# Retention states of the samples: increments in four row strips and four banks, token products as two wide ones

**Profiler page.** The page is one execution under the profiler, slowest core; times in us unless marked ns, Lnnn a source line. Parts: engine busy times, 40 slices in busy tenths (PEclk is TensorE's granted clock), DMA queues, the critical chain, the costliest instruction groups (busy, mean ns, idle before and its releaser), DMA issues.

```text
span 1434.5 us, 13764 instructions
## 1 busy us (share of the span) xinstructions
PE 1167.1 (81%) x4760; PEld 555.9 (39%) x4761; DVE 434.7 (30%) x876; ACT 186.8 (13%) x378; POOL 195.2 (14%) x306
## 2 busy tenths in 40 slices
PE   5994666947779998749999999998994877899880
PEld 4642343433223333234364554544444323333330
DVE  0499443441001111162332432324035001111115
ACT  1012232101111111111100111011001111111110
POOL 1394100120000100001102111121001100010000
PEclk9997676959889999969999999999995888999995
DMA  9601370348999989762554626534025599998943
GB/s 341 227 1 45 116 293 30 140 170 321 391 412 372 374 347 375 267 228 88 191 191 138 220 82 220 191 132 176 29 117 205 211 412 401 406 364 321 376 172 112
DMA packets 81640, 330.01 MB, mean 230 GB/s; under 512 B 7111, under 2 KB 16263, under 8 KB 73269
## 3 DMA queue, kind: packets, MB, share of 16 engines
q1 hardware_dynamic: 60205, 262.32, 47.2%
q0 software_dynamic: 16512, 53.19, 10.6%
q10 hardware_dynamic: 4880, 13.93, 2.9%
HBM read 299.84 MB, written 35.23 MB: 234 GB/s over the span
## 4 chain that ended last, share of the span: by engine, by line
PE 64%; DMA 15%; DVE 13%; issue 3%; ACT 2%; POOL 1%; SPq 1%; ACTq 0%; POOLq 0%; DVEq 0%
PE ps L1556 16%; PE ps L1641 12%; DMA ring<-in_w_e_up_dram 11%; PE ps L1580 7%; DVE scratch L1294 5%; PE ps L1960 4%; PE ps L1860 4%; PE ps L1887 3%; PE ps L1679 2%; PE ps L1873 2%; PE ps L1825 2%; DMA y_rows<-scratch 2%; DMA ring<-in_w_in_a_dram 1%; PE ps L1878 1%; POOL scratch L754 1%
## 5 line engine op out<-in xcount | busy, mean ns | idle before, releaser
L1556 PE MATMUL ps<-ring,scratch 128*64 128x512 f32 x1280 | 313.8, 647 | 84.1 <-DMA ring<-in_w_e_up_dram 61.5
L1556 PEld LDWEIGHTS ps<-ring,scratch 128*64 128x64 f32 x1280 | 110.6, 149 | 257.8 <-issue 257.2
L1641 PE MATMUL ps<-xT,ring 128*128 128x320 f32 x640 | 189.1, 457 | 4.3 <-DMA ring<-in_w_in_a_dram 3.5
L1204 DVE SCALAR_TENSOR_TENSOR scratch<-scratch,ps 64x512 f32<-64x512 f32 x40 | 29.9, 747 | 414.4 <-ACT scratch L813 414.4
L1641 PEld LDWEIGHTS ps<-xT,ring 128*128 128x128 f32 x640 | 127.8, 202 | 66.9 <-issue 22.6
L1580 PE MATMUL ps<-ring,scratch 128*64 128x512 f32 x640 | 145.1, 592 | 2.3 <-ACT scratch L817 2.3
L1580 PEld LDWEIGHTS ps<-ring,scratch 128*64 128x64 f32 x640 | 52.8, 137 | 85.8 <-issue 85.8
L1452 DVE SCALAR_TENSOR_TENSOR scratch<-scratch,ps 128x512 f32<-128x512 f32 x64 | 44.0, 687 | 138.3 <-PE ps L1887 131.2
L1294 DVE SCALAR_TENSOR_TENSOR scratch<-scratch 128x256 f32<-128x256 f32 x120 | 75.6, 705 | 0.0
L813 ACT ACTIVATE scratch<-ps 64x512 f32<-64x512 f32 x40 | 23.7, 593 | 371.8 <-PE ps L1556 371.8
L1960 PE MATMUL ps<-ring,scratch 128*128 128x512 f32 x128 | 57.6, 612 | 1.0 <-issue 1.0
(11 more groups left out here) (301 smaller groups left out, 1080.5 us busy)
## 6 DMA issues: line engine op xcount, KB each, us to landing
ring<-in_w_e_gate_dram SPq DMA_DIRECT2D x32, 2048.0 KB, 12.8
ring<-in_w_e_up_dram SPq DMA_DIRECT2D x32, 2048.0 KB, 17.4
ring<-in_w_e_down_dram SPq DMA_DIRECT2D x32, 2048.0 KB, 10.0
scratch<-in_state_ret_dram POOLq DMA_DIRECT2D x32, 512.0 KB, 5.7
ring<-in_w_in_c_dram SPq DMA_DIRECT2D x8, 2048.0 KB, 12.5
out_ret_sample_dram<-scratch POOLq DMA_DIRECT2D x32, 512.0 KB, 4.3
ring<-in_w_in_a_dram SPq DMA_DIRECT2D x5, 2048.0 KB, 21.6
ring<-in_w_in_c_dram SPq DMA_DIRECT2D x8, 1024.0 KB, 8.8
```

The costliest lines, as they stand in the source:

```text
L1204: dve.scalar_tensor_tensor(hid[HALF[hf], :], sg[HALF[hf], :], tabf[HALF[hf], bass.ds(i, 1), 2], ps[HALF[hf], B_GU + hf, :], ALU.mult, ALU. ...
L1556: ins = pe.matmul(ps[HALF[hf if j else 1 - hf], B_GU + hf, :], xgT[:, k, HALF[hf]], ring[:, slot + j, k * D_FF:(k + 1) * D_FF], start=k == ...
L1641: ins = pe.matmul(bank(j)[:, 0:TOK], w[:, k, k0:k0 + P], xT[:, k, :], start=k == 0, stop=k == KD - 1)
```

**Old kernel.**

| | us |
|---|---|
| median of 3 runs | 1446.97 |
| the runs | 1429.8, 1448.68, 1446.97 |
| the profiled execution | 1436.33 |
| its span | 1434.5 |
| TensorE busy | 1167.1 (81%) |
| VectorE busy | 434.7 (30%) |
| ScalarE busy | 186.8 (13%) |
| GpSimd busy | 195.2 (14%) |
| mean granted TensorE clock | 0.879 of full |

**Computes.**

```python
def _retention(q, k, v, s0):
    ...
    def step(s, inp):
        qc, kc, vc = inp
        sc = jnp.einsum('bihd,bjhd->bhij', qc, kc) * d_intra
        o = jnp.einsum('bhij,bjhe->bihe', sc, vc) + jnp.einsum('bihd,bhde->bihe', qc * q_dec[:, :, None], s)
        s = s * c_dec[:, None, None] + jnp.einsum('bjhd,bjhe->bhde', kc * k_dec[:, :, None], vc)
        return s, o
```

**Modification.** The samples' tokens lie on both halves of the partitions. Their values are copied and summed on 128 partitions (rows 64 to 127 hold what rows 0 to 63 hold). Their keys go to a tile `kds` of 128 x 128, half c of the 256 key columns on partition half c, and `kdm` is masked in one instruction per pair on 128 partitions by 128 columns. The four increments of a pair thus start from four different 32-row strips (64c + 32j), and since the banks 3 to 6 are now shared in rotation by increments, S1, S2, gate blocks and the second chunk's values, they stand in four different banks.

The token products are one wide product per output bank: DVE writes the decayed scores into `scp`, in which each sequence's 8 columns stand at the place of its strip and the other columns stay zero, the first four sequences of the order on partition half 0 and the others on half 1. Two products of 64 rows by 128 columns open the two output banks; the state products add to them. The two memsets and `os_zero` are gone.

```diff
@@ planner @@
-                for name, b in ((("sc", h), 5), (("kd", h, 0), 0), (("kd", h, 1), 2), (("gg", h, 0), 6),
-                                (("o", h, 2), 1), (("o", h, 3), 7), (("o", h, 0), 0), (("v", h, 1), 2), (("gg", h, 1), 6),
-                                (("o", h, 1), 2), (("gg", h, 2), 6), (("gg", h, 3), 6)):
+                for name, b in ((("sc", h), 5), (("kd", h, 0), 0), (("kd", h, 1), 2),
+                                (("o", h, 2), 1), (("o", h, 3), 7), (("o", h, 0), 0), (("o", h, 1), 2)):
                     plan(name, b)
...
-                for n, name in enumerate(new_states(0) + both("S1") + new_states(1) + new_states(2) + both("S2") + new_states(3)):
-                    plan(name, 3 + n % 3)
+                shared = [("gg", h, 0)] + new_states(0) + both("S1") + [("v", h, 1)] + new_states(1) + [("gg", h, 1)]
+                shared += new_states(2) + both("S2") + [("gg", h, 2)] + new_states(3) + [("gg", h, 3)]
+                for n, name in enumerate(shared):
+                    plan(name, 3 + (3 + n) % 4)
@@ GpSimd @@
-                kd_src = kd[0:64, 2, :]
                 for m in range(4):
-                    pool.tensor_scalar(kdm[0:64, m, :], kd_src, own[0:64, m:m + 1], None, ALU.mult).then_inc(S["kdm_set"], 1)
+                    pool.tensor_scalar(kdm[:, m, :], kds, own[:, m:m + 1], None, ALU.mult).then_inc(S["kdm_set"], 1)
@@ ScalarE @@
-                act.activation(vh[0:64, 2, :], bank(("v", h, 2))[0:64, :], ACT.Copy).then_inc(S["v_half"], 1)
+                act.activation(vh[:, 2, :], bank(("v", h, 2)), ACT.Copy).then_inc(S["v_half"], 1)
...
-                act.activation(kd[0:64, 2, :], bank(("kd", h, 1))[0:64, 0:256], ACT.Copy, scale=kdec[0:64, 2, h:h + 1]).then_inc(read(("kd", h, 1)), 1)
+                for c in range(2):
+                    ins = act.activation(kds[HALF[c], :], bank(("kd", h, 1))[0:64, c * P:c * P + P], ACT.Copy, scale=kdec[0:64, 2, h:h + 1])
+                ins.then_inc(read(("kd", h, 1)), 1)
@@ VectorE @@
+            dve.memset(scp, 0.0)
...
-                dve.tensor_tensor(vh[0:64, 2, :], vh[0:64, 2, :], bank(("v", h, 2))[64:128, :], ALU.add).then_inc(read(("v", h, 2)), 1)
+                for i in range(2):
+                    ins = dve.tensor_tensor(vh[HALF[i], 2, :], vh[HALF[i], 2, :], bank(("v", h, 2))[HALF[1 - i], :], ALU.add)
+                ins.then_inc(read(("v", h, 2)), 1)
...
-                dve.tensor_tensor(sc[0:64, 256:320], b[0:64, 256:320], sdec[0:64, h, :], ALU.mult).then_inc(read(("sc", h)), 1)
-
-                for t in (2, 3):
-                    claim(dve, ("o", h, t))
-                    dve.memset(bank(("o", h, t)), 0.0).then_inc(S["os_zero"], 1)
+                bs = b[0:64, 256:320].rearrange("p (v b t) -> p b v t", v=2, b=4)
+                ds = sdec[0:64, h, :].rearrange("p (v b t) -> p b v t", v=2, b=4)
+                for q in range(2):
+                    to = scp[HALF[q], :].rearrange("p (u v r) -> p u v r", u=2, v=2)[:, :, :, 0:8]
+                    ins = dve.tensor_tensor(to, bs[:, 2 * q:2 * q + 2], ds[:, 2 * q:2 * q + 2], ALU.mult)
+                ins.then_inc(read(("sc", h)), 1)
@@ TensorE, sample_pair @@
-                            pe.matmul(bank(("o", h, 2 + p // 4))[32 * (p % 4):32 * (p % 4) + 8, :],
-                                      qd[:, c, P + b * 8:P + b * 8 + 8], s0b[:, n % S0_RING, c, :], start=c == 0, stop=False)
-                    for j in range(2):
-                        p = 2 * m + j
-                        b = SEQ_ORDER[p]
-                        ins = pe.matmul(bank(("o", h, 2 + p // 4))[32 * (p % 4):32 * (p % 4) + 8, :],
-                                        sc[0:64, 256 + b * 8:256 + b * 8 + 8], vh[0:64, 2, :], start=False, stop=True)
+                            ins = pe.matmul(bank(("o", h, 2 + p // 4))[32 * (p % 4):32 * (p % 4) + 8, :],
+                                            qd[:, c, P + b * 8:P + b * 8 + 8], s0b[:, n % S0_RING, c, :], start=False, stop=c == 1)
...
-                            rows32 = slice(32 * j, 32 * j + 32)
+                            rows32 = slice(64 * c + 32 * j, 64 * c + 32 * j + 32)
                             claim(pe, job)
-                            pe.matmul(bank(job), kdm[rows32, m, c * P:c * P + P], vh[rows32, 2, :], start=True, stop=True).then_inc(full(job), 1)
+                            pe.matmul(bank(job), kdm[rows32, m, :], vh[rows32, 2, :], start=True, stop=True).then_inc(full(job), 1)
@@ TensorE, before the first pair of a head @@
-                pe.wait_ge(S["os_zero"], 2 * (h + 1))
+                for q in range(2):
+                    claim(pe, ("o", h, 2 + q))
+                    pe.matmul(bank(("o", h, 2 + q)), scp[HALF[q], :], vh[HALF[q], 2, :], start=True, stop=False)
                 pe.wait_ge(S["kdm_set"], 4 * (h + 1))
```

More of the change, by code:

```diff
@@ L144, in host_tables @@
     own = np.zeros((P, 4))
-    own[:64] = i[:, None] % 32 // 8 == np.arange(4)[None]
+    own[:64] = own[64:] = i[:, None] % 32 // 8 == np.arange(4)[None]
     put(tbc, TBC, "own", own)
@@ L215, in build @@
         C = carve(("q", 2 * TOK), ("k", 2 * TOK), ("qd", 2 * (TOK - P)), ("v", 3 * DV_C), ("g", 16 * TOK),
-                  ("kd", 3 * DK_C), ("kdm", 4 * TOK), ("sc", 2 * P + 64), ("S", 2 * DV_C), ("o", 4 * DV_C),
+                  ("kd", 2 * DK_C + P), ("kdm", 4 * TOK), ("sc", 2 * P), ("scp", P), ("S", 2 * DV_C), ("o", 4 * DV_C),
                   ("s0", S0_RING * 2 * DV_C), ("tbc", TBC_W), ("small", 64),
@@ L385, in build @@
                  QB_set SS_bias ps_done ao_zero ao_read_k att_ss att_std att_done ao_done u_out tbc_in
-                 qk_rot kdm_set os_zero on_var on_std sn_done S2_done S2_out g_done ln_in ln_var
+                 qk_rot kdm_set on_var on_std sn_done S2_done S2_out g_done ln_in ln_var
                  ln_std x_done x_kept pick_set tok_full tok_set lgs_ready lg_exp mask_ready entry_set entries rows_in plan_ready v_half
@@ L440, in build @@
         gT = C["g"].rearrange("p (k t) -> p k t", k=16)
-        kd = C["kd"].rearrange("p (t d) -> p t d", t=3)
-        kdm = C["kdm"][:, 0:4 * DK_C].rearrange("p (m d) -> p m d", m=4)
-        sc = C["sc"]
+        kd = C["kd"][:, 0:2 * DK_C].rearrange("p (t d) -> p t d", t=2)
+        kds = C["kd"][:, 2 * DK_C:]
+        kdm = C["kdm"][:, 0:4 * P].rearrange("p (m d) -> p m d", m=4)
+        sc, scp = C["sc"], C["scp"]
         St = C["S"].rearrange("p (c e) -> p c e", c=2)
```

**Estimate beforehand.** TensorE was taken to bound the kernel (64% of the chain), busy 362.5 of the retention stage's 370.4 us. Terms of -44.9 us took the profiled 1436.3 to 1391.4; +5.3 towards the median gave 1397 us, range 1380 to 1422.

**After the run.** Change in run time: -3.7%.

The changed kernel takes 1386.2 us (median of four runs, 1385.0 to 1388.2) against 1441.7 before; the ratio is 0.9625 with a 95% interval of 0.9551 to 0.9699. Forecast were 1397 us and a range of 1380 to 1422. The profiled execution took 1385.6 us, 50.7 less than the one before.

What follows compares the result with a forecast made beforehand.

Steps and rivals of the forecast that it cites:

- Increments: Retention stage: 12 of 16 pairs fall from 2.95 to 1.90 us, four to 1.0; -20.4 us.
- the account of the strips: Increments: with four row strips and four banks, all four products make one round, taken as 1.0 us.
- rival C: Increments: four row strips do not run together; two at a time 1400 us, in turn 1428; chance 6%.
- Token products: Retention stage: 16 x 0.96 us leave, two wide products per head add 4.0; net -11.4 us.
- Masked keys: Retention stage: TensorE's wait on GpSimd goes, -2.9 us; GpSimd's instructions taken at half their price.
- The clock: Retention stage: six of eight 3.4 us stretches at clock 0.50, around sample pairs, go; -10.2 us.
- Rival B: Retention stage: the clock falls as often as before; 10.2 us more, 1407 us; chance 18%.
- The sum: Whole kernel: -20.4 - 11.4 - 2.9 - 10.2 = -44.9 us.
- the step from the profiled execution half way to the median: Whole time: +5.3 us, from 1391.4 to 1396.7, as the profiled run was among the lower.
- D: Fourth pair of each head: states arrive late by DMA; 12 us more if every head is hit, 1409; chance 6%.
- faster by over 2%: Whole kernel: chance 0.85, from the forecast, nearly all of B, half of C and most of D.
- E: Retention stage: TensorE's clock stays low; 1436 us if low for 97 us, 1468 for half the stage; chance 4%.

Runs made afterwards that it cites:

- e3: The changed kernel with increments on two row strips as before (keys and masked keys to match), four banks kept; 1392.0 us, ratio 0.9689.
- e4: The changed kernel with the old bank plan of three banks, four row strips kept; 1410.1 us, ratio 0.9811.
- e6: The changed kernel with every state product (8 columns, 128 rows) done twice; 1416.2 us.
- e10: The changed kernel with two more products per pair, on 32 rows in one strip, ahead of the increments; 1417.0 us.
- e11: The changed kernel with four more products per pair, on 32 rows in one strip, ahead of the increments; 1447.6 us.
- e1: The changed kernel with the wide token products alone; increments on two row strips and three banks as before; 1410.8 us, ratio 0.9832.

**Why the prediction was right, and where it was not.**

**Increments, -20.4 forecast.** Measured 48.83 - 27.45 = 21.4: before, ten groups of 2.95 and six of 3.2; after, 4 x 1.99, 8 x 1.90 and 4 x 1.07. Both the 1.90 us until the first bank returns and its twelve places were right. But the account of the strips was too kind: by e3 and e4 the fourth bank does nearly all, and rival C (two at a time) was indeed worth only 3.5 us of groups (31.0 - 27.5).

**Token products, -11.4.** Measured 16 x 0.96 = 15.4 and 4 x 1.06 = 4.2, so -11.1 before rounding. **Masked keys, -2.9.** The wait went. GpSimd's four instructions fell from 3.65 only to 2.36, not to half, but the wide products cover them.

**The clock, -10.2 (six of eight).** All eight falls went, 13.6 us, of which 1.6 are in the groups above. That the number was near is luck in part, for its reason, "products that fill 8 of 128 columns or 32 of 128 rows", did not hold as it stands: doubled eight-column products brought no fall (e6), two more products on 32 rows none (e10), and four of them two (e11). What the runs show is that the fourth bank takes falls away: four in e1 and in e4, none in e3 and in the changed kernel. Why it does stays open. Rival B was wrong for the changed kernel, and half right for the tokens alone, where four falls stayed. That TensorE was busy ahead of a fall was true of the windows cited, but the group itself held a stop, 0.75 us in the earlier trace rows that stands on the weight loads' row only; I read it for its price and not for the clock.

**The sum.** -21.4 - 11.1 - 2.9 - 12.0 = -47.4; the stage shrank by 45.8. The other 1.6 is at its entry, where the four first blocks, at a clock still low from the wait before them, took longer than before. The chain of the kernel before and of the changed one, whose second row is the gate block that took 5.88 us in the earlier trace rows:

```profile
633.41 18.88 PE ps L1641 x64
```

```profile
634.05 20.49 PE ps L1648 x64
...
689.70 4.57 PE ps L1648 x16
```

Its 4.57 us are the 4.31 of a full clock and 0.26 more at its start, behind the stop. The stage thus came within 0.9 us of the forecast's 44.9, by terms that cancel: the clock and the groups gave 1.8 and 1.0 more than forecast, the token products 0.3 less, and the entry took 1.6 that the forecast did not have. The 10.5 us between 1396.7 and 1386.2 lie elsewhere. Some 5 are the step from the profiled execution half way to the median, which the changed kernel did not ask for (its own profiled execution, 1385.6, lies at its median), and some 5 the stretches outside the stage, where the forecast had no change; 2.2 of them are the low clock that reached into the projection before.

Two numbers of the range do not follow from what is given for them. B or D with 7 us more are 1414 and 1416, not 1422, and the shares named for "faster by over 2%" add up to about 0.9, not 0.85. The measured time lies far from both ends.

**Rivals D and E.** No state was late: the loads landed as quickly as before, and TensorE has no wait on DMA in its rows of the stage. The clock rose where E had it fall.

```profile
DMA to landing us min/median/max: 3.8/5.6/9.1
```

**What to carry to other kernels.**

When short products wait for a bank, count rounds and banks apart: a group costs the longer of its rounds and the time until its reader gives the first bank back, if its follower claims that bank (1.90 us here). If its last member claims it, the group costs that time and one round more (2.95). One more bank may bring what looks like the gain of more strips, and a piece of unrelated work placed between group and follower brings the rest. After that, look at the granted clock around the group: the eight falls before cost 13.6 us, about as much as the sixteen stops of 0.75.

**What was not expected.**

The low clock came without long idle time: before, and in e1 and e4, 3.4 us at 0.50 followed groups in which TensorE stood for 0.75 to 0.77 us, while twelve stops of 0.85 us in the changed kernel brought none, nor did 3.5 us of products on 8 of 128 columns. The Trainium skill, TensorE: Matmul & The Clock Gate, part on the HAM clock gate, ties the gate to how busy the engine has been recently. The runs agree in so far as bare stops of 0.85 us brought no fall. But ahead of e11's second fall the profile counts TensorE as busy for 3.40 of 3.40 us, and no run shows what counts as busy there.
